# Final norm of a hybrid decoder layer on Trainium2: the last six expert rows summed on TensorE, the norm of block 1 done bank by bank

## Chip, core and metric

One core of one Trainium2 chip runs the whole kernel. The metric is the device time of one execution in microseconds (us). The engines are named as in the profile: PE (TensorE), DVE (VectorE), ACT (ScalarE), POOL (GpSimd, which issues the gathers here) and SP (which issues the other transfers).

## What is computed

One decoder layer in float32 on 256 tokens of width 2048: a token mixer, a cross-attention and a retrieval step, each followed by a layer norm. The change touches the end of the last step alone:

```python
def one_block(args):
    xb, eb, gb = args
    h = jax.nn.gelu(jnp.einsum('td,ted->te', xb, expert_u[eb]), approximate=False)
    return jnp.einsum('te,ted->td', gb * h, expert_v[eb])

h = layer_norm(ALPHA * h + ff, ln3_g[l], ln3_b[l])

def layer_norm(x, g, b):
    mu = jnp.mean(xf, axis=-1, keepdims=True)
    var = jnp.mean(jnp.square(xf - mu), axis=-1, keepdims=True)
    return ((xf - mu) * lax.rsqrt(var + LN_EPS) * g + b).astype(x.dtype)
```

Each token has 128 experts (8 heads of 16). For expert e the token's row of `peer_u` gives a dot product with h; its gelu times the gate is the weight of the token's row of `peer_v` in the sum `ff`. The norm of alpha*h + ff is the output.

## The kernel before

The 256 tokens are two blocks of 128, one token on each of the 128 partitions. Steps s = 0 to 127 are the experts of block 0, s = 128 to 255 (`NE` = 128, `TB` = 2) those of block 1. For each step POOL gathers one row of `peer_u` ("U", s) and one of `peer_v` ("V", s) for every token, 128 x 2048 float32 (1 MB) each, into a ring of row buffers. The order of all 512 gathers is the list `ARRIVALS`, and `row_buffers` gives each its buffer; both are fixed when the program is built. The list ends U 254, V 250, U 255, V 251, V 252, V 253, V 254, V 255.

DVE makes the dot product of each U row (`dot`, L1613). ACT makes the gelu and the weight (`weigh_row`, L1568 and L1569). A V row is then added in one of two ways, and `on_vector(s)` says which. On DVE, `add_row` (L1623) adds weight times row to `sums[tb]` in the SBUF, which begins as alpha*h. On PE, ACT writes the weights onto the diagonal of a 128 x 128 matrix (L1574, one of four slots of `diag`, in turn), and four matrix products of 128 x 512 (L1143) add diag times row to the four PSUM banks `Y`: `B` for block 0, `PJ` for block 1. From s = 192 on, odd steps go to DVE and even ones to PE. `v_used` counts the rows that PE has used up, `v_summed` those of DVE; a slot of `diag` is written again only when its row is used up.

When all rows of a block are in, `last_norm` on DVE adds the banks to `sums[tb]` and takes the statistics (L2056, L2057, L2058), subtracts the mean and multiplies by the gain (L2062), waits for ACT's root (L1593), takes its reciprocal (L2064), and applies it and the shift (L2067). Each quarter of 512 columns that is done counts up `fin_done`, and SP sends it out (L584). For block 0 this happens inside the stream of rows, at s = 144; for block 1 it is the end of the program. The gain `fin_g` and shift `fin_b` were spread over the partitions earlier: `spread_row` on PE (L913) multiplies a constant column of 1/128 by one row of the vector, which lies on a single partition (`VECTOR_AT`: 0 and 64, or 32 and 96), and ACT copies the banks out times 128 (L1388).

Of the kernel before, what the change touches and what calls it, by code (L numbers as in the profile page):

```python
# [49 lines left out]
SOON = 78  # L50
GATED = 118
BEGUN = 12
VECTOR_AT = ((0, 64), (32, 96))
SCORES = SLOTS + 2 * RING
OPEN, SHUT = 46, 18
# [95 lines left out]
def on_vector(s):  # L151

    if s < SOON:
        return True
    return s % 2 == 1 if s >= NE + 64 else s % 3 == 2


# [105 lines left out]
def trunk_layer(nc, x_tok, x_cols, mem_cols, units, const, hits, rel_bias, lb_logits, hg_norm, ln2_cols, kv_g, ik_g, ik_b,  # L263
# [3 lines left out]
    with ExitStack() as ctx:  # L267
# [104 lines left out]
        cmax, cneg, csum, crec = (inside(small, 132 + n, 1) for n in range(4))  # L372
        ln2_g, ln2_b = inside(small, 136, KT), inside(small, 152, KT)
        warm = inside(small, 168, 1)
        g8 = inside(small, 176, 8)

        PS = ctx.enter_context(nc.psum_tensor("PS", [P, 8, 512], F32))
# [90 lines left out]
        vec_in, lnrow_ps, lnrow_sb = (sem(n) for n in ("vec_in", "lnrow_ps", "lnrow_sb"))  # L468
        gh_done, diag_done = sem("gh_done"), sem("diag_done")
        var3_done, root3_done, fin_done = sem("var3_done"), sem("root3_done"), sem("fin_done")  # L470

        block = ctx.enter_context(nc.Block())

# [2 lines left out]
        def _(sp):  # L476
# [101 lines left out]
            sp.wait_ge(h_final, 2)  # L578
            load_vectors(2)
            for tb in range(TB):  # L580
                done = acc if tb == 0 else fin_x
                for c in range(4):
                    sp.wait_ge(fin_done, 4 * tb + c + 1)
                    sp.dma_start(out[tb][:, c * 512:(c + 1) * 512], done[:, c * 512:(c + 1) * 512]).then_inc(out_done, 16)  # L584
# [3 lines left out]
        @block.gpsimd  # L588
        def _(pool):
            nc.gpsimd.memset(eps_ln, LN_EPS).then_inc(eps_set, 1)  # L590
            nc.gpsimd.memset(eps_rms, RMS_EPS).then_inc(eps_set, 1)
            pool.dma_start(lbr, lb_logits).then_inc(row_in, 16)
            pool.dma_start(hgn, hg_norm).then_inc(row_in, 16)
            pool.dma_start(inside(small, 136, 2 * KT), ln2_cols).then_inc(ln2c_in, 16)
            pool.dma_start(row_kv, kv_g.partition_broadcast(P)).then_inc(norm_rows_in[0], 16)
            pool.dma_start(row_ikg, ik_g.partition_broadcast(P)).then_inc(norm_rows_in[0], 16)
            pool.dma_start(row_ikb, ik_b.partition_broadcast(P)).then_inc(norm_rows_in[0], 16)
            pool.dma_start(table[0:32, 0:384], hits).then_inc(rb_in, 16)
            pool.dma_start(table[0:32, 384:400], rel_bias).then_inc(rb_in, 16)
            pool.wait_ge(evac_done, evacuated(0, "F", 2))  # L600
            pool.dma_start(mem_t, mem_cols).then_inc(mem_in, 16)

            pool.wait_ge(rb_sb, 1)
            for n in range(UPM):
                pool.wait_ge(evac_done, evacuated(0, "CK", n))
                pool.dma_start(rb_scratch[:, n * 16:(n + 1) * 16, :],  # L606
                               table[0:16, 512:896].unsqueeze(1).to_broadcast([16, 16, 384])).then_inc(rb_out, 16)
            pool.dma_start(H0, x_tok[:, 0:D]).then_inc(xtok_in[0], 16)
            pool.dma_start(kc_scratch, kc_t).then_inc(kept_out, 16)

            for n in range(2):
                if n:
                    pool.wait_ge(h_done, 1)
                else:
                    pool.wait_ge(mixb_done, 4)
                pool.dma_start(ln_g[0], ln_rows[2 * n].partition_broadcast(P)).then_inc(ln_in[0], 16)  # L616
                pool.dma_start(ln_b[0], ln_rows[2 * n + 1].partition_broadcast(P)).then_inc(ln_in[0], 16)
                if n == 0:

                    pool.wait_ge(evac_done, evacuated(0, "CV", UPM - 1))  # L620
                    for b in range(2):
                        pool.dma_start(vc_scratch.rearrange("p (m b x) -> p b m x", m=MEM_HEADS, b=2)[:, b],
                                       vc_t.rearrange("p (b m x) -> p b m x", b=2, m=MEM_HEADS)[:, b]).then_inc(kept_out, 16)


            pool.wait_ge(kept_out, 48)
            pool.wait_ge(co_ps, MEM_HEADS)

            def gather(kind, s):

                tb, e = divmod(s, NE)
                b, _, before = ROWS[kind, s]
                if kind == "U" and e % PK == 0:
                    pool.wait_ge(chosen, s // PK + 1)
                if before is None:
                    if b == SCORES:
                        pool.wait_ge(chosen, PEER_HEADS)
                    elif b >= SLOTS:

                        pool.wait_ge(proj_done, max(p for p in range(LOADS) if p % RING == (b - SLOTS) // 2) + 1)  # L640
                elif before[0] == "U":
                    pool.wait_ge(dot_done, before[1] + 1)
                elif on_vector(before[1]):
                    pool.wait_ge(v_summed, summed_to(before[1]))
                else:
                    pool.wait_ge(v_used, used_to(before[1]))
                nc.gpsimd.indirect_dma_start(  # L647
                    out=rows[b], out_offset=None, in_=peer_u if kind == "U" else peer_v,
                    in_offset=bass.IndirectOffsetOnAxis(ap=experts[tb][:, e:e + 1], axis=0),
                ).then_inc(row_landed[b], 16)  # L650

            for kind, s in ARRIVALS:
                gather(kind, s)
# [3 lines left out]
        def _(pe):  # L657
# [472 lines left out]
            for s in range(SOON, TB * NE):  # L1130
                tb, e = divmod(s, NE)
                Y = PJ if tb else B
                if s == NE - 16:
                    spread_row(5, PJ)
                if s == NE:
                    pe.wait_ge(lnrow_sb, 24)
                if not on_vector(s):
                    n = used_to(s)
                    b, nth, _ = ROWS["V", s]
                    pe.wait_ge(diag_done, n)  # L1140
                    pe.wait_ge(row_landed[b], 16 * (nth + 1))
                    for c in range(4):
                        ins = mm(Y[c], diag[:, n % 4 * P:(n % 4 + 1) * P], rows[b][:, c * 512:(c + 1) * 512],  # L1143
                                 start=n == first_used[tb], stop=False, skip_group_check=True)
                    ins.then_inc(v_used, 1)


        @block.scalar
        def _(act):
# [28 lines left out]
            def norms(tb):  # L1178
# [3 lines left out]
                if tb == 0:  # L1182
                    act.wait_ge(lbd_done, 1)
                    mark(fn(lbr, lbr, ACT.Exp), lbe_done, 1)
                    act.wait_ge(eps_set, 2)
                mark(fn(cn, ckv, ACT.Square, accum_out=ss), ss_done, tb + 1)
                chain.link(fn(rs0, ss, ACT.Ln, scale=1.0 / 256, bias=eps_rms))
                mark(fn(rs0, rs0, ACT.Exp, scale=-0.5), rn_done, 2 * tb + 1)
# [401 lines left out]
                weigh_row(s)  # L1590
            load_root()
            act.wait_ge(var3_done, 2)
            mark(fn(rs3, mv3[:, 1:2], ACT.Sqrt, bias=eps_ln), root3_done, 2)  # L1593


        @block.vector
        def _(dve):
# [451 lines left out]
                turn(4)  # L2049
            assert at[0] == LATE  # L2050

            def last_norm(tb, banks, done):

                parts = [sums[tb][:, c * 512:(c + 1) * 512] for c in range(4)]
                for c in range(4):
                    link(v.tensor_tensor(parts[c], parts[c], banks[c], ALU.add))  # L2056
                    link(v.bn_stats(stats[:, 48 + 6 * c:54 + 6 * c], parts[c]))  # L2057
                mark(v.bn_aggr(mv3, stats[:, 48:72]), var3_done, tb + 1)  # L2058
                dve.wait_ge(lnrow_sb, 24)
                for c in range(4):  # L2060
                    cols = slice(c * 512, (c + 1) * 512)
                    link(v.scalar_tensor_tensor(done[:, cols], parts[c], mv3[:, 0:1], fin_g[:, cols], ALU.subtract, ALU.mult))  # L2062
                dve.wait_ge(root3_done, tb + 1)
                link(v.reciprocal(rs3, rs3))  # L2064
                for c in range(4):
                    cols = slice(c * 512, (c + 1) * 512)
                    mark(v.scalar_tensor_tensor(done[:, cols], done[:, cols], rs3, fin_b[:, cols], ALU.mult, ALU.add),  # L2067
                         fin_done, 4 * tb + c + 1)

            for kind, s in ARRIVALS[LATE:]:  # L2070
                if kind == "U":
                    dot(s)
                    k, more = divmod(s - NE, 6)
                    if more == 1 and k + 3 < PEER_HEADS:
                        choose(1, k + 3)
                else:
                    if s == GATED + 8:
                        weigh(1)
                    if s == NE + PK:
                        dve.wait_ge(v_used, used_to(NE - 1))  # L2080
                        last_norm(0, B, acc)
                    if on_vector(s):
                        add_row(s)
            dve.wait_ge(v_used, used_to(TB * NE - 1))
            last_norm(1, PJ, fin_x)
# [1 line left out]
def columns(a):  # L2087

# [66 lines left out]
```

## Time and profile before

| what | us |
|---|---|
| median of three runs | 3007.34 (3007.17 to 3008.66) |
| the profiled execution, its own time | 3007.34 |
| its span, first to last instruction | 3005.5 |
| last instruction of DVE ends, from the span's start | 3002.61 |
| PE busy in the span | 2532.1 |
| DVE busy in the span | 1459.7 |

The span is the time between the first and the last instruction that the profiler recorded; 1.84 us of the execution's own time lie outside it. All later places are given in us from the span's start. PE's matrix products in float32 show as two instructions each, so four products are "x8" in a row. PEld is the loading of their weights. The granted clock is TensorE's, as a share of 2.4 GHz.

### The profile page before, as it was taken

To read this page: it belongs to the slowest core of one execution; us is meant where nothing else is said; L and a number is where in the kernel's file an instruction comes from. 1 tells how busy PE (TensorE), PEld (TensorE's weight loads), DVE (VectorE), ACT (ScalarE), POOL (GpSimd) and SP (SyncE) were. 2 spreads that over 40 slices of the span, in tenths; PEclk is the share of its full clock that TensorE was granted. 3 is DMA by queue.
4 is the path that set the end of the run, shared out by engine and by line. 5 is a ranking of instruction groups with operands and counts; after the bars stand their busy time and mean duration, and the time that the engine had idled before them with its cause. 6 is when DMAs were issued, how large, how long until landed. Compare 5 with 4: busy or idle time off the path is not lost. (4 is left out here: it accounts for less than half of the span.)

```text
span 3005.5 us, 39080 instructions
## 1 busy us (share of the span) xinstructions
PE 2532.1 (84%) x16840; PEld 2162.1 (72%) x16840; DVE 1459.7 (49%) x1853; ACT 435.9 (15%) x955; POOL 825.2 (27%) x543
## 2 busy tenths in 40 slices
PE   8998999999999999899987898679787666665554
PEld 7998999999899899888987888578662222222221
DVE  0123401010151065886435555645699856556666
ACT  1121100021011011211100220011110112111110
POOL 0000000000000011333312333324257665655662
PEclk9999999999999999999999999889888887887877
DMA  8775577777847789999999999999999999999997
GB/s 332 268 296 201 195 305 294 288 301 271 331 158 285 260 351 425 424 423 422 424 424 423 415 418 399 422 408 423 404 422 422 421 422 422 422 422 422 422 422 302
DMA packets 126315, 1090.26 MB, mean 363 GB/s; under 512 B 13480, under 2 KB 22232, under 8 KB 28224
## 3 DMA queue, kind: packets, MB, share of 16 engines
q1 hardware_dynamic: 49696, 535.83, 45.1%
q0 software_dynamic: 76448, 551.94, 44.3%
q8 instruction: 133, 2.18, 0.3%
q14 instruction: 38, 0.31, 0.0%
HBM read 1078.28 MB, written 9.44 MB: 362 GB/s over the span
## 5 line engine op out<-in xcount | busy, mean ns | idle before, releaser
L682 PE MATMUL PS<-arena 128*128 128x128 f32 (+1 forms) x12672 | 1634.5, 291 | 61.3 <-DMA arena<-units 36.9
L682 PEld LDWEIGHTS PS<-arena 128*128 128x128 f32 x12672 | 1576.0, 194 | 117.0 <-issue 34.2
L1613 DVE CUSTOM_DVE_ANT_0 arena<-arena 128x2048 f32<-128x2048 f32 x256 | 586.8, 2292 | 324.7 <-DMA arena<-peer_u,arena 315.9
L1143 PE MATMUL PS<-arena 128*128 128x512 f32 x864 | 486.8, 723 | 281.1 <-DMA arena<-peer_v,arena 264.5
L647 POOL DMA_INDIRECT arena<-peer_u,arena x256 | 404.6, 1581 | 745.3 <-DVE arena L1613 401.3
L1143 PEld LDWEIGHTS PS<-arena 128*128 128x128 f32 x864 | 194.0, 233 | 573.8 <-issue 525.4
L647 POOL DMA_INDIRECT arena<-peer_v,arena x256 | 405.9, 1586 | 481.7 <-DVE arena L1623 170.0
L1623 DVE SCALAR_TENSOR_TENSOR arena<-arena 128x2048 f32<-128x2048 f32 x148 | 348.1, 2352 | 134.3 <-DMA arena<-peer_v,arena 130.6
L1160 ACT ACTIVATE arena<-PS 128x512 f32<-128x512 f32 (+3 forms) x154 | 79.4, 516 | 1220.1 <-PE PS L682 957.9
L716 PE MATMUL PS<-arena 128*128 128x128 f32 x1792 | 204.7, 277 | 12.4 <-ACT arena L1282 12.4
L716 PEld LDWEIGHTS PS<-arena 128*128 128x128 f32 x1792 | 203.4, 194 | 14.1 <-ACT arena L1282 13.0
L1574 ACT ACTIVATE arena<-arena 128x128 f32<-128x128 f32 x108 | 43.4, 402 | 496.4 <-PE PS L1143 495.8
L616 POOL DMA_DIRECT2D arena<-ln_rows x2 | 1.3, 641 | 370.8 <-DVE arena L2004 370.8
L762 PE MATMUL PS<-arena 128*128 128x128 f32 x166 | 29.8, 317 | 86.6 <-DVE arena L1892 28.0
L1827 DVE TENSOR_TENSOR arena<-arena 128x1024 f32<-128x1024 f32 x64 | 78.4, 1225 | 31.7 <-PE PS L716 23.5
L762 PEld LDWEIGHTS PS<-arena 128*128 128x128 f32 x166 | 22.6, 163 | 90.7 <-issue 37.8
L1883 DVE TENSOR_TENSOR arena<-PS,arena 128x512 f32<-128x512 f32 x12 | 8.3, 692 | 151.6 <-PE PS L865 122.9
L606 POOL DMA_DIRECT2D rb_scratch<-arena x8 | 4.5, 568 | 224.8 <-ACT arena L1160 224.8
L1899 DVE SCALAR_TENSOR_TENSOR arena<-arena 128x512 f32<-128x512 f32 x16 | 11.1, 692 | 104.3 <-ACT arena L1160 104.1
L1945 DVE TENSOR_REDUCE arena<-PS 128x1 f32<-128x256 f32 x8 | 3.4, 425 | 103.4 <-PE PS L939 103.4
L1743 DVE TENSOR_TENSOR arena<-PS,arena 128x512 f32<-128x512 f32 x8 | 5.5, 692 | 84.4 <-ACT arena L1207 84.4
L1838 DVE TENSOR_TENSOR arena<-PS,arena 128x128 f32<-128x128 f32 x48 | 14.0, 292 | 63.7 <-PE PS L716 63.2
(199 smaller groups left out, 1166.4 us busy)
## 6 DMA issues: line engine op xcount, KB each, us to landing
arena<-units SPq DMA_DIRECT2D x243, 2048.0 KB, 10.8
arena<-w_ukv SPq DMA_DIRECT2D x16, 512.0 KB, 12.9
arena<-ln_rows POOLq DMA_DIRECT2D x4, 1024.0 KB, 18.8
arena<-peer_u,arena POOLq DMA_INDIRECT x256, 24.8
arena<-peer_v,arena POOLq DMA_INDIRECT x256, 24.1
rb_scratch<-arena POOLq DMA_DIRECT2D x8, 384.0 KB, 8.6
arena<-rb_scratch SPq DMA_DIRECT2D x12, 256.0 KB, 12.9
arena<-units SPq DMA_DIRECT2D x4, 512.0 KB, 8.7
```

Source lines behind the costliest of these rows:

```text
L647: nc.gpsimd.indirect_dma_start(out=rows[b], out_offset=None, in_=peer_u if kind == "U" else peer_v, in_offset=bass.IndirectOffsetOnAxis(ap ...
L682: ins = mm(bank[:, first:first + rhs.shape[1]], lhs, rhs, start=k == 0, stop=k == KT - 1)
L716: ins = mm(bank[:, 0:P], lhs, rhs, start=start and k == 0, stop=k == KT // 2 - 1, skip_group_check=True)
L762: return nc.tensor.transpose(dst, src, ident)
L1143: ins = mm(Y[c], diag[:, n % 4 * P:(n % 4 + 1) * P], rows[b][:, c * 512:(c + 1) * 512], start=n == first_used[tb], stop=False, skip_group_ ...
L1160: mark(fn(dst, src, how, scale=scale), evac_done, evacuated(tb, name, j))
L1574: mark(fn(diag[:, n % 4 * P:(n % 4 + 1) * P], ident, ACT.Copy, scale=gh), diag_done, n)
L1613: mark(v.tensor_tensor_reduce(rows[b], rows[b], h_tok[tb], 1.0, 0.0, ALU.mult, ALU.add, dots[tb][:, e:e + 1]), dot_done, s + 1)
L1623: mark(v.scalar_tensor_tensor(sums[tb], rows[b], gates[tb][:, e:e + 1], sums[tb], ALU.mult, ALU.add), v_summed, summed_to(s))
L1827: mark(v.tensor_tensor(dst, a, b, how), w_summed, 4 * n + i + 1)
L1838: mark(v.tensor_tensor(kv_place(name, j, f, t), bank[:, 0:P], part, ALU.add), combined, 3 * n + i + 1)
L1899: link(v.scalar_tensor_tensor(cols, cols, ALPHA, yz[j % 2], ALU.mult, ALU.add))
```

## The change

Steps 250 to 255 all go to PE (`CLOSING` = 250), so that DVE's last added row is V 249. Ahead of step 253 (`JOINED`) PE adds DVE's sums of block 1 to the banks `PJ` by four products with the identity, and puts shift/128 into the banks `B` by four products of a single partition. DVE's norm of block 1 (`norm_last`) reads the banks `PJ` directly, takes the statistics of each bank as it is finished, and makes (x - mean) times gain into `fin_x`. The root is taken by ACT of 128 squared times (variance + eps), and DVE's reciprocal of it is rstd/128. ACT puts that on a diagonal (L1623 of the kernel after), PE multiplies it into `fin_x` on top of the shift in `B`, and ACT copies the banks out times 128 into `sums[1]`, from where SP sends them. `norm_first` is the old norm for block 0, written in place.

```diff
+CLOSING = TB * NE - 6
+JOINED = TB * NE - 3
...
     if s < SOON:
         return True
+    if s >= CLOSING:
+        return False
     return s % 2 == 1 if s >= NE + 64 else s % 3 == 2
...
             for tb in range(TB):
-                done = acc if tb == 0 else fin_x
+                done = sums[tb]
...
+            nc.gpsimd.memset(eps_wide, float(np.float32(LN_EPS)) * P * P).then_inc(eps_set, 1)
...
+                if s == JOINED:
+
+                    pe.wait_ge(v_summed, summed_to(CLOSING))
+                    for c in range(4):
+                        mm(PJ[c], ident, sums[1][:, c * 512:(c + 1) * 512], start=False, stop=False, skip_group_check=True)
+
+                    pe.wait_ge(fin_done, 4)
+                    for c in range(4):
+                        at = slice(VECTOR_AT[1][c // 2], VECTOR_AT[1][c // 2] + 1)
+                        mm(B[c], mean_m[at, :], row_vectors[2][c % 2][at, :], start=True, stop=False, skip_group_check=True)
...
-                    ins.then_inc(v_used, 1)
+                        if s == TB * NE - 1:
+                            ins.then_inc(end_sums, 1)
+                    if s < TB * NE - 1:
+                        ins.then_inc(v_used, 1)
+
+            pe.wait_ge(end_diag, 1)
+            for c in range(4):
+                pe.wait_ge(end_scaled, c + 1)
+                mm(B[c], diag[:, 0:P], fin_x[:, c * 512:(c + 1) * 512], start=False, stop=True,
+                   skip_group_check=True).then_inc(end_ps, 1)
...
-            mark(fn(rs3, mv3[:, 1:2], ACT.Sqrt, bias=eps_ln), root3_done, 2)
+            mark(fn(rs3, mv3[:, 1:2], ACT.Sqrt, scale=float(P * P), bias=eps_wide), root3_done, 2)
+            act.wait_ge(end_rec, 1)
+            act.wait_ge(v_used, used_to(TB * NE - 2))
+            fn(diag[:, 0:P], ident, ACT.Copy, scale=rs3).then_inc(end_diag, 1)
+            for c in range(4):
+                act.wait_ge(end_ps, c + 1)
+                fn(sums[1][:, c * 512:(c + 1) * 512], B[c], ACT.Copy, scale=float(P)).then_inc(fin_done, 1)
...
+            def norm_last():
+
+                for c in range(4):
+                    dve.wait_ge(end_sums, c + 1)
+                    link(v.bn_stats(stats[:, 48 + 6 * c:54 + 6 * c], PJ[c]))
+                mark(v.bn_aggr(mv3, stats[:, 48:72]), var3_done, 2)
+                for c in range(4):
+                    cols = slice(c * 512, (c + 1) * 512)
+                    v.scalar_tensor_tensor(fin_x[:, cols], PJ[c], mv3[:, 0:1], fin_g[:, cols],
+                                           ALU.subtract, ALU.mult).then_inc(end_scaled, 1)
+                    if c == 0:
+                        dve.wait_ge(root3_done, 2)
+                        v.reciprocal(rs3, rs3).then_inc(end_rec, 1)
...
-            dve.wait_ge(v_used, used_to(TB * NE - 1))
-            last_norm(1, PJ, fin_x)
+            norm_last()
```

The end of DVE's program before, from its last dot product (L1613) on; L1623 are the additions of V 251, V 253 and V 255:

```order
L1613 ISA arena 128x1
L1623 SCALAR_TENSOR_TENSOR arena<-arena 128x2048 [waits row_landed11,gh_done,dot_done]
L1623 SCALAR_TENSOR_TENSOR arena<-arena 128x2048 [waits row_landed5,gh_done,v_summed]
L1623 SCALAR_TENSOR_TENSOR arena<-arena 128x2048 [waits row_landed7,gh_done,v_summed]
L2056 TENSOR_TENSOR arena<-arena,PS 128x512 [waits v_used,v_summed]
L2057 BN_STATS arena<-arena 128x6 [waits dve_chain]
...
L2058 BN_AGGR arena<-arena 128x2 [waits dve_chain]
L2062 SCALAR_TENSOR_TENSOR arena<-arena 128x512 [waits lnrow_sb,var3_done]
L2062 SCALAR_TENSOR_TENSOR arena<-arena 128x512 [waits dve_chain] x3
L2064 RECIPROCAL arena<-arena 128x1 [waits root3_done,dve_chain]
L2067 SCALAR_TENSOR_TENSOR arena<-arena 128x512 [waits dve_chain]
L2067 SCALAR_TENSOR_TENSOR arena<-arena 128x512 [waits fin_done] x3
```

And after, from the same dot product (now L1646) on:

```order
L1646 ISA arena 128x1
L2106 BN_STATS arena<-PS 128x6 [waits end_sums,dot_done]
L2106 BN_STATS arena<-PS 128x6 [waits end_sums,dve_chain] x3
L2107 BN_AGGR arena<-arena 128x2 [waits dve_chain]
L2110 SCALAR_TENSOR_TENSOR arena<-PS,arena 128x512 [waits var3_done]
L2114 RECIPROCAL arena<-arena 128x1 [waits root3_done]
L2110 SCALAR_TENSOR_TENSOR arena<-PS,arena 128x512 x3
```

The three additions, the four additions of the banks and the four last passes have left DVE, and only the first of the four subtractions stands ahead of the reciprocal.

The end of PE's program before, with the rows V 252 and V 254:

```order
L1143 MATMUL PS<-arena 128x512 [waits row_landed4,diag_done]
L1143 MATMUL PS<-arena 128x512 x3
L1143 MATMUL PS<-arena 128x512 [waits row_landed6,diag_done]
L1143 MATMUL PS<-arena 128x512 x3
L267 UNCONDITIONAL_BRANCH
```

And after, from V 251 (buffer 11) on:

```order
L1161 MATMUL PS<-arena 128x512 [waits row_landed11,diag_done]
L1161 MATMUL PS<-arena 128x512 x3
L1161 MATMUL PS<-arena 128x512 [waits row_landed4,diag_done]
L1161 MATMUL PS<-arena 128x512 x3
L1149 MATMUL PS<-arena 128x512 [waits v_summed]
L1149 MATMUL PS<-arena 128x512 x3
L1154 MATMUL PS<-arena 128x512 [waits fin_done]
L1154 MATMUL PS<-arena 128x512 x3
L1161 MATMUL PS<-arena 128x512 [waits row_landed5,diag_done]
...
L1161 MATMUL PS<-arena 128x512 [waits row_landed7,diag_done]
L1161 MATMUL PS<-arena 128x512 x3
L1171 MATMUL PS<-arena 128x512 [waits end_scaled,end_diag]
L1171 MATMUL PS<-arena 128x512 [waits end_scaled] x3
```

Where two groups of four products stood behind V 250, there are now eight: the five rows V 251 to V 255, the joining of the sums (L1149), the shift (L1154), and the last products (L1171).

## Rows read from the trace of the kernel before

**Rows 1.** The page: span, and shares of PE and of the transfers in 40 slices
```profile
span 3005.5 us, 39080 instructions
...
PE   8998999999999999899987898679787666665554
...
DMA  8775577777847789999999999999999999999997
```

**Rows 2.** The chain that ended last, in order of time: start, us, what
```profile
2961.35 26.20 DMA arena<-peer_v,arena
...
2987.67 2.36 DVE arena L1623
...
2990.05 0.70 DVE arena L2056
...
2995.13 0.71 DVE arena L2057
...
2995.86 0.28 DVE arena L2058
...
2996.16 0.76 DVE arena L2062
...
2999.30 0.18 DVE arena L2064
```

**Rows 3.** Timeline of the end: start, us, engine, line, [idle before <- releaser]
```profile
2967.88 2.35 DVE L1623 SCALAR_TENSOR_TENSOR arena<-arena 128x2048 f32<-128x2048 f32 x1 [2.67 <-DMA arena<-peer_v,arena]
...
2972.86 3.67 PE L1143 MATMUL PS<-arena 128*128 128x512 f32 x8 [1.09 <-DMA arena<-peer_v,arena]
...
2977.81 2.35 DVE L1623 SCALAR_TENSOR_TENSOR arena<-arena 128x2048 f32<-128x2048 f32 x1 [0.16 <-DMA arena<-peer_v,arena]
...
2980.31 8.80 PE L1143 MATMUL PS<-arena 128*128 128x512 f32 x16 [3.78 <-DMA arena<-peer_v,arena]
...
2996.22 0.30 ACT L1593 ACTIVATE arena<-arena 128x1 f32<-128x1 f32 x1 [16.43 <-DVE arena L2058]
...
2999.50 3.11 DVE L2067 SCALAR_TENSOR_TENSOR arena<-arena 128x512 f32<-128x512 f32 x4
3000.28 2.69 SPq L584 DMA_DIRECT2D out<-arena  x4
```

**Rows 4.** Timeline of the weight loads of one long stretch, first and last of 23
```profile
2524.12 0.19 PEld L1143 LDWEIGHTS PS<-arena 128*128 128x128 f32 x1 [0.24 <-issue]
...
2533.56 0.19 PEld L1143 LDWEIGHTS PS<-arena 128*128 128x128 f32 x1 [0.24 <-issue]
```

**Rows 5.** Timeline of PE about one spreading of a vector
```profile
2367.85 1.99 PE L913 MATMUL PS<-arena 1*128 1x512 f32 x8
2369.77 3.70 PE L1143 MATMUL PS<-arena 128*128 128x512 f32 x8
```

**Rows 6.** Groups of ACT and DVE by form: count, busy us, mean ns
```profile
L1574 ACT ACTIVATE arena<-arena 128x128 f32<-128x128 f32 x108 | 43.4, 402 | 496.4 <-PE PS L1143 495.8
...
L1388 ACT ACTIVATE arena<-PS 128x512 f32<-128x512 f32 x24 | 12.4, 603 | 18.2 <-PE PS L913 18.2
...
L2056 DVE TENSOR_TENSOR arena<-arena,PS 128x512 f32<-128x512 f32 x8 | 5.5, 687 | 0.3
```

**Rows 7.** Timeline: ACT and PE take over from one another
```profile
2902.33 3.67 PE L1143 MATMUL PS<-arena 128*128 128x512 f32 x8 [1.66 <-DMA arena<-peer_v,arena]
...
2906.10 0.40 ACT L1574 ACTIVATE arena<-arena 128x128 f32<-128x128 f32 x1 [3.34 <-PE PS L1143]
```

**Rows 8.** Stretches about V 252, PE's L1143 alone: PE busy, PEld busy, PEclk
```profile
2976.60:2980.30 3.70, 0.00 (x0) 0.02 (x1) 1.00 0.98 410
...
2981.10:2984.60 3.50, 3.50 (x5) 1.35 (x4) 0.52 0.23 91
```

**Rows 9.** Timeline of PE after pauses of 2.2 to 2.9 us, three of ten
```profile
2222.08 16.27 PE L1143 MATMUL PS<-arena 128*128 128x512 f32 x32 [2.74 <-DMA arena<-peer_v,arena]
...
2680.14 8.80 PE L1143 MATMUL PS<-arena 128*128 128x512 f32 x16 [2.28 <-DMA arena<-peer_v,arena]
...
2797.96 3.67 PE L1143 MATMUL PS<-arena 128*128 128x512 f32 x8 [2.38 <-DMA arena<-peer_v,arena]
```

**Rows 10.** Timeline of PE after pauses under 2 us, first of 21
```profile
2274.55 3.67 PE L1143 MATMUL PS<-arena 128*128 128x512 f32 x8 [1.30 <-DMA arena<-peer_v,arena]
```

More of the change, by code:

```diff
@@ L374, in trunk_layer @@
         warm = inside(small, 168, 1)
+        eps_wide = inside(small, 169, 1)
         g8 = inside(small, 176, 8)
@@ L470, in trunk_layer @@
         var3_done, root3_done, fin_done = sem("var3_done"), sem("root3_done"), sem("fin_done")
+        end_sums, end_scaled, end_rec, end_diag, end_ps = (
+            sem(n) for n in ("end_sums", "end_scaled", "end_rec", "end_diag", "end_ps"))
         block = ctx.enter_context(nc.Block())
@@ L1184, in norms @@
                     mark(fn(lbr, lbr, ACT.Exp), lbe_done, 1)
-                    act.wait_ge(eps_set, 2)
+                    act.wait_ge(eps_set, 3)
                 mark(fn(cn, ckv, ACT.Square, accum_out=ss), ss_done, tb + 1)
@@ L2050, in _, with norm_first @@
             assert at[0] == LATE
-            def last_norm(tb, banks, done):
-                parts = [sums[tb][:, c * 512:(c + 1) * 512] for c in range(4)]
+            def norm_first():
+                parts = [acc[:, c * 512:(c + 1) * 512] for c in range(4)]
                 for c in range(4):
-                    link(v.tensor_tensor(parts[c], parts[c], banks[c], ALU.add))
+                    link(v.tensor_tensor(parts[c], parts[c], B[c], ALU.add))
                     link(v.bn_stats(stats[:, 48 + 6 * c:54 + 6 * c], parts[c]))
-                mark(v.bn_aggr(mv3, stats[:, 48:72]), var3_done, tb + 1)
+                mark(v.bn_aggr(mv3, stats[:, 48:72]), var3_done, 1)
                 dve.wait_ge(lnrow_sb, 24)
@@ L2061, in last_norm @@
                     cols = slice(c * 512, (c + 1) * 512)
-                    link(v.scalar_tensor_tensor(done[:, cols], parts[c], mv3[:, 0:1], fin_g[:, cols], ALU.subtract, ALU.mult))
-                dve.wait_ge(root3_done, tb + 1)
+                    link(v.scalar_tensor_tensor(parts[c], parts[c], mv3[:, 0:1], fin_g[:, cols], ALU.subtract, ALU.mult))
+                dve.wait_ge(root3_done, 1)
                 link(v.reciprocal(rs3, rs3))
@@ L2066, in last_norm @@
                     cols = slice(c * 512, (c + 1) * 512)
-                    mark(v.scalar_tensor_tensor(done[:, cols], done[:, cols], rs3, fin_b[:, cols], ALU.mult, ALU.add),
-                         fin_done, 4 * tb + c + 1)
+                    mark(v.scalar_tensor_tensor(parts[c], parts[c], rs3, fin_b[:, cols], ALU.mult, ALU.add), fin_done, c + 1)
+            def norm_last():
[10 more added lines that the diff above has]
+                        v.reciprocal(rs3, rs3).then_inc(end_rec, 1)
             for kind, s in ARRIVALS[LATE:]:
@@ L2080, in _ @@
                         dve.wait_ge(v_used, used_to(NE - 1))
-                        last_norm(0, B, acc)
+                        norm_first()
                     if on_vector(s):
                         add_row(s)
-            dve.wait_ge(v_used, used_to(TB * NE - 1))
-            last_norm(1, PJ, fin_x)
+            norm_last()
 def columns(a):
```

## The prediction, as put on record

> **What bounds the kernel now.** The page first: in the slices behind the middle the transfers are busy in 9 tenths throughout and PE falls to 5 or 4 tenths at the end [rows 1]. So the last stage waits for gathered rows, and an engine counts only where its work comes after a row has landed. The chain of waits shows the exact end: a transfer until 2987.55, DVE's addition of V 255, and then nothing but DVE's norm, which ends at 2999.50 + 3.11 = 3002.61 [rows 2, 3]. From the addition's end at about 2990.03 this norm takes 12.6 us. SP's last issue follows, and the span closes 2.89 us after DVE's end, at 3005.5 [rows 1, 3]. The timeline tells who has room before that. Consecutive transfers land about 2.5 us apart (V 251 is taken up at 2977.81, V 252 at 2980.31) [rows 3]. DVE adds a row in 2.35 us, just inside that spacing; PE had every second row only. The reader is to see that PE's 3.67 us for a row [rows 3] is longer than the spacing.
>
> **The change, part by part.** The rows that land before V 251 are treated as before, so I begin there.
>
> *PE's price for one row.* Over a long stretch at the full clock 23 weight loads go from 2524.12 to 2533.56, 22 steps of 0.429 us [rows 4]. A row is eight instructions: 3.43 us, and 0.24 more before the last result of a run is out, since one row alone shows 3.67 [rows 3]. The join has the same shape (four products 128x128 by 128x512 in float32): 3.43 us.
>
> *The shift.* Its four products have one partition. The same operation stood at 2367.85 and the next row began at 2369.77 [rows 5]: 1.92 us, not 3.43. The products of partition 32 and of partition 96 evidently overlap.
> "TensorEngine Tiling (Array Packing)" of the Trainium skill (Key Properties) says that changing the tiling mode drains the engine. A drain on the way in and on the way out would cost at most the 0.24 us tail twice, and the sum would be 0.5 us longer. The trace has 8 such products inside 1.92 us from start to next start, whatever drain there was, so I keep 1.92.
>
> *The backlog.* PE ends V 250 at 2972.86 + 3.67 = 2976.53 [rows 3] and can begin V 251 when it lands; DVE's start at 2977.81 [rows 3] and PE's usual 0.03 us later give 2977.84. From there it never waits again: five rows and the join are 6 x 3.43 = 20.58, the shift 1.92, sum 22.50, and the last bank is complete 0.24 later, at **3000.58**. The row V 255, landed at about 2987.6 [rows 2], then waits nearly 10 us for its turn. ACT's diagonals don't slow this: that of V 255 needs V 251 used up, at about 2981.3. The wait for DVE's sums is free too, since V 249 is added by 2967.88 + 2.35 = 2970.23 [rows 3], and the wait for block 0's norm is far back. DVE has nothing to do in this time.
>
> *The new tail.* Handing over from PE to ACT took 0.10 us (2902.33 + 3.67 to 2906.10) [rows 7]; I take that for each change of engine, as from DVE to ACT's root (2996.12 to 2996.22) [rows 2, 3]. Statistics of banks 0 to 2 are taken while PE is still on the later banks (0.73 a bank against 0.86). Behind the last bank: 0.10, statistics 0.73, their joining 0.30 (starts 2995.13, 2995.86, 2996.16) [rows 2], the first subtraction 0.79 (a quarter of 2999.30 - 2996.16) [rows 2], with ACT's root of 0.30 us hidden behind it [rows 3], the reciprocal 0.16, handing over 0.10, the diagonal 0.40 [rows 6], handing over 0.10: PE begins its last products **2.68** behind the backlog. At the full clock they take 3.67; DVE's other three subtractions, at 0.79 each, stay ahead of them at 0.86. Then 0.10 and ACT's copy of the last bank, 0.60 [rows 6]: 7.05 in all, against 12.6 before. So the norm itself is 5.5 us shorter.
> The statistics and the subtraction now read PSUM, where no row shows these two operations at 512 columns. The nearest row is the old addition with one operand in PSUM: 0.69 us [rows 6], as long as the statistics from SBUF. I take nothing; the bounds are 0 and 0.2 us.
> "Perfetto Trace Analysis" of the Trainium skill (Optimizing Scalar/DVE Operations) gives DVE about 60 ns of access overhead on SBUF and 125 ns on PSUM. An estimate by that page is 0.13 us more for the two instructions on the path.
>
> *Small things.* One more memset at the program's start is 0.1 us on POOL ahead of loads that the first products don't need; they wait for SP's. Block 0's norm has the same instructions, in place. SP still sends four quarters, the last behind the last mark, so 2.89 stays.
>
> *Sum at the full clock.* The last mark comes at 3000.58 + 7.05 = 3007.63 instead of 3002.61: **+5.0 us**.
>
> *The clock.* PE now pauses 2.68 us before its last products. In the pause before V 252 (3.78 us) the granted clock was still 1.00; soon after the restart it fell to the lower level, 1.2 of 2.4 GHz (0.52 over 3.50 us), and the 16 instructions took 8.80 us [rows 3, 8] instead of 16 x 0.429 + 0.24 = 7.10: a loss of 1.7. After pauses under 2 us a row of eight always took 3.67, 21 of 21 (first at 2274.55, last at 2972.86) [rows 3, 10]. After pauses of 2.2 to 2.9 us, from 2222.08 to 2797.96, eight of ten stretches show the loss and two don't [rows 9]. So the backlog, behind a pause of 1.3 us, should run at the full clock, and the last products probably not. They last only 3.4 us, so part of the slow time can miss them: I take 1.4 of bounds 0 and 1.7. That makes **+6.4 us**. The profiled execution's time is the median itself, 3007.34, so the forecast is 3007.34 + 6.4 = 3013.7.
> "TensorE: Matmul & The Clock Gate" of the Trainium skill (Part 1) has the throttled level as the default and activity as what releases it; the trace agrees, in that the loss follows pauses and no dense stretch shows one once it is fast.
>
> **The rivals.** A: *the forecast*, last products partly at the lower clock, 3013.1 to 3014.2, 48%.
> B: *the full clock to the end.* For it: two of ten such pauses, and 22 us of dense work ahead of this one, where the ten had a row or two. +5.0, 3012.3, 38%.
> C: *the clock falls once more ahead of the last products*, because V 250 or V 251 stands differently to the slow time that follows V 248's long pause. Against it are the 21 rows above. Another 1.7 on the path: +8.1, 3015.4, 10%.
> D, on the other side: *PE keeps pace with the landings*. If PE's starts were bound by the landings and not by its own products, V 255 would end at 2987.7 + 3.67 = 2991.4, the last mark stand at 2998.4, and the kernel take 3003.1, 4.2 us less. It decides at a backlog that ends at 3002.61 - 7.05 = 2995.56: the 22.5 us from V 251 on would have to shrink to 17.5. The only thing for it is that one of the seven groups, the shift, does overlap; the rows V 252 and V 254 ran back to back at the full price [rows 3]. 4%.
>
> **How the numbers follow.** A measurement of this kernel can tell about 0.2% from no change, 6.0 us. A lies on the slower side of that in most of its width (41 of its 48%), B on the near side (34 of 38%), C beyond it. Slower by over 0.2%: 0.41 + 0.04 + 0.10 = 0.55. Within: 0.07 + 0.34 = 0.41. Faster: 0.04. The range goes from B less 0.9 (hand-overs that overlap, and the 1.5 us by which the three runs of before differ) to C plus 0.2: 3011.4 to 3015.6; it leaves out D and the far edges.
>
> **What the profile after would show.** PE without a gap of over 0.3 us from about 2977.8 to 3000.6, 56 instructions, the eight of the shift in about 1.9 us; DVE idle from its last dot product (about 2977.6) until PE's first finished bank near 2998; the first statistics at about 2998; ACT's diagonal about 2.2 us behind PE's last bank; the last products in 3.7 us (B) or over 4.5 (A); DVE's subtractions ahead of each of them. Wrong would be the forecast if PE's starts in the backlog were spaced by landings (D), or if a slow stretch stood inside the backlog (C). Half a microsecond in the tail already moves the time over the bound of 0.2%, so sign and size are surer than the side of the bound.

## The result, and the profile after

The changed kernel takes 3014.7 us in the median of 19 runs (3011.96 to 3017.75); the kernel before, run beside it on the same chips, 3008.57 us (3006.8 to 3013.7). The ratio is 1.0017, with a 95% interval of 1.0011 to 1.0023: slower by 0.17%, 5.1 us, and somewhere between 3.3 and 6.9 us; the two medians by themselves lie 6.1 us apart, inside that interval. The interval leaves out "no change", so the kernel is slower. It doesn't leave out either side of the 0.2% that the prediction took as its bound. The profiled execution took 3015.72 us with a span of 3013.9.

The chain of waits of the kernel after, in order of time (start, us, what), shows who sets the end now:

```profile
2955.70 23.96 DMA arena<-peer_v,arena
2979.66 0.14 issue
2979.79 7.10 PE PS L1161 x16
2986.90 3.43 PE PS L1149 x8
2990.33 1.92 PE PS L1154 x8
2992.25 10.51 PE PS L1161 x24
...
3002.86 0.71 DVE arena L2106
...
3003.59 0.27 DVE arena L2107
...
3003.89 0.75 DVE arena L2110
...
3004.79 0.41 ACT arena L1623
...
3005.25 5.16 PE PS L1171 x8
3010.40 0.02 issue
3010.43 0.60 ACT arena L1626
```

Before, the chain went from a landing through 2.36 us of DVE (V 255) into the norm [rows 2]. Now it leaves the transfers at 2979.66, with V 251, and stays with PE for 23 us. The last row lands about 10 us later and isn't in the chain at all: nobody waits for it.

The timeline of the same end, in which the last field is what ended the idle time before the row:

```profile
2979.79 7.10 PE L1161 MATMUL PS<-arena 128*128 128x512 f32 x16 [1.30 <-DMA arena<-peer_v,arena]
2986.73 3.60 PE L1149 MATMUL PS<-arena 128*128 128x512 f32 x8
2990.26 1.99 PE L1154 MATMUL PS<-arena 1*128 1x512 f32 x8
2992.18 10.57 PE L1161 MATMUL PS<-arena 128*128 128x512 f32 x24
...
3000.28 0.70 DVE L2106 BATCH_NORM_STATS2 arena<-PS 128x6 f32<-128x512 f32 x1 [20.67 <-PE PS L1161]
...
3002.86 0.70 DVE L2106 BATCH_NORM_STATS2 arena<-PS 128x6 f32<-128x512 f32 x1 [0.16 <-PE PS L1161]
...
3004.56 0.15 DVE L2114 RECIPROCAL arena<-arena 128x1 f32<-128x1 f32 x1
...
3005.25 5.14 PE L1171 MATMUL PS<-arena 128*128 128x512 f32 x8 [2.50 <-ACT arena L1623]
```

DVE stands idle for 20.67 us, waiting for PE, where it used to add three rows (the first of them stands in [rows 3], the last in [rows 2]). The last products take 5.14 us instead of the 3.67 of a row at the full clock [rows 3], behind a pause of 2.50. The busy times by stretch give the clock (columns: PE, PEld, DVE, ACT, POOL busy, then PEclk, share of the transfers, GB/s):

```profile
2990.00:3000.00 10.00, 10.00 (x27) 4.23 (x27) 0.00 (x0) 0.00 (x0) 0.00 (x0) 1.00 0.00 0
...
3006.00:3008.00 2.00, 2.00 (x4) 0.70 (x3) 0.68 (x2) 0.60 (x1) 0.00 (x0) 0.50 0.00 0
```

1.00 in the backlog, 0.50 (1.2 GHz) in the last products.

To compare ends, I count from the take-up of V 251 to the end of the span; up to V 250 the kernels run the same work. Before: 2977.81 to 3005.5, 27.7 us. After: 2979.79 to 3013.9, 34.1 us, so 6.4 more. The other 2.0 us by which the two spans differ (8.4 in all) arose before V 251, where its place wanders: it lay between 2976.9 and 2983.9 in the executions below.

### The profile page after: what moved, and what is told of

Read it like the earlier page. It is cut to its first block and busy times, and to the rows that moved or that the text cites. A ratio compares the mean times of both kernels' runs of the same rounds, so it can differ in the third digit from the quotient of the medians.

```text
span 3013.9 us, 39178 instructions
## 1 busy us (share of the span) xinstructions
PE 2544.1 (84%) x16888; PEld 2166.4 (72%) x16888; DVE 1446.5 (48%) x1842; ACT 440.1 (15%) x963; POOL 828.1 (27%) x544
## 5 line engine op out<-in xcount | busy, mean ns | idle before, releaser
L1646 DVE CUSTOM_DVE_ANT_0 arena<-arena 128x2048 f32<-128x2048 f32 x256 | 586.8, 2292 | 352.3 <-DMA arena<-peer_u,arena 344.2
L655 POOL DMA_INDIRECT arena<-peer_u,arena x256 | 396.9, 1550 | 751.2 <-DVE arena L1646 415.7
L655 POOL DMA_INDIRECT arena<-peer_v,arena x256 | 416.5, 1627 | 475.1 <-DVE arena L1656 169.9
L1656 DVE SCALAR_TENSOR_TENSOR arena<-arena 128x2048 f32<-128x2048 f32 x145 | 341.0, 2352 | 128.0 <-DMA arena<-peer_v,arena 124.6
```

Source lines behind the costliest of these rows:

```text
L655: nc.gpsimd.indirect_dma_start(out=rows[b], out_offset=None, in_=peer_u if kind == "U" else peer_v, in_offset=bass.IndirectOffsetOnAxis(ap ...
L1646: mark(v.tensor_tensor_reduce(rows[b], rows[b], h_tok[tb], 1.0, 0.0, ALU.mult, ALU.add, dots[tb][:, e:e + 1]), dot_done, s + 1)
L1656: mark(v.scalar_tensor_tensor(sums[tb], rows[b], gates[tb][:, e:e + 1], sums[tb], ALU.mult, ALU.add), v_summed, summed_to(s))
```

## Experiments

All stretches are from the take-up of V 251 to the end of the span, one profiled execution each; the ratio is to the kernel before on the same chips, with its interval, from 11 or 12 runs of the kernel and 33 or 35 of the one before (19 and 19 for "after"). An interval is some 5 us wide (4 for "after"): the ratios bear out the order of the kernels, but a difference of 1 or 2 us between two of them rests on one stretch each.

| kernel | V 251 at | span | stretch | ratio |
|---|---|---|---|---|
| before | 2977.81 | 3005.5 | 27.7 | |
| after | 2979.79 | 3013.9 | 34.1 | 1.0017 (1.0011 to 1.0023) |
| rows alone | 2978.23 | 3011.2 | 33.0 | 1.0020 (1.0011 to 1.0029) |
| norm alone | 2982.45 | 3008.1 | 25.7 | 1.0001 (0.9992 to 1.0010) |
| join ahead of V 250 | 2981.55 | 3012.4 | 30.9 | 1.0008 (0.9999 to 1.0016) |
| shift in the pause | 2976.93 | 3009.2 | 32.3 | 1.0012 (1.0003 to 1.0020) |
| shift twice | 2978.46 | 3012.8 | 34.3 | 1.0017 (1.0009 to 1.0026) |
| full shift in the pause | 2981.57 | 3012.8 | 31.2 | 1.0009 (1.0000 to 1.0018) |
| V 255 in quarters | 2980.37 | 3006.4 | 26.0 | 0.9991 (0.9982 to 1.0000) |
| quarters, full shift | 2980.75 | 3005.2 | 24.5 | 0.9990 (0.9981 to 0.9999) |

**The rows alone.** The kernel before, with one rule more:

```diff
     if s < SOON:
         return True
+    if s >= TB * NE - 6:
+        return False
     return s % 2 == 1 if s >= NE + 64 else s % 3 == 2
```

> The kernel before with one part of the change alone: the rows V 250 to V 255 all go to PE, while the joining of the sums and the whole norm stay with DVE as before. Measured from the take-up of V 251 to the end of the span, the kernel before took 27.7 us and the changed one 34.1. Theory 1 (PE's backlog costs the time, the new norm gives some back): five rows at 3.43 are 17.15, plus 0.24 and a hand-over of 0.10, then the old norm's 12.6 and 2.9 to the end of the span: 33.0 us, 5.3 more than before, with PE without a gap from V 251 on. Theory 2 (the rows cost nothing, the new norm is what is slow): about 27.7.

Measured: 33.0 us. Its timeline has the five rows as one block:

```profile
2978.23 17.41 PE L1145 MATMUL PS<-arena 128*128 128x512 f32 x40 [1.30 <-DMA arena<-peer_v,arena]
...
2995.74 0.69 DVE L2058 TENSOR_TENSOR arena<-arena,PS 128x512 f32<-128x512 f32 x1 [17.70 <-PE PS L1145]
```

40 instructions in 17.41 us, as 5 x 3.43 + 0.24 says, and DVE waits for their end. Theory 2 is out: giving the last rows to PE alone costs 5.3 us of the stretch, and the ratio (6.0 us, 3.3 to 8.7) agrees.

**The norm alone.** The rows divided as before, the join behind DVE's last addition, and the old join ahead of s = 253 left out; the shift products keep their place there. The kernel after, with:

```diff
-    if s >= CLOSING:
-        return False
...
+            pe.wait_ge(v_summed, summed_to(TB * NE - 1))
+            for c in range(4):
+                mm(PJ[c], ident, sums[1][:, c * 512:(c + 1) * 512], start=False, stop=False,
+                   skip_group_check=True).then_inc(end_sums, 1)
             pe.wait_ge(end_diag, 1)
```

> The changed kernel with the rows divided as before (V 251, V 253 and V 255 on DVE, V 252 and V 254 on PE), the join moved behind DVE's last addition, and the new norm: the norm's part of the change alone. Counted from the take-up of V 251: V 255 is taken up at 9.9 us, added at 12.2, joined by 16.0, last products from 18.5, and 0.7 us for the copy and 2.9 to the span's end behind them. Theory 1 (the norm gains, PE's backlog loses): 25.7 us at the full clock, 27.2 with a slow stretch in the last products, against 27.7 before, so 0.5 to 2.0 us faster than before. Theory 2 (the new norm is itself the loss): 33 or more.

Measured: 25.7 us, 2.0 less than before. The new norm is no loss, even with the join's 3.7 us on the path:

```profile
2992.29 2.35 DVE L1651 SCALAR_TENSOR_TENSOR arena<-arena 128x2048 f32<-128x2048 f32 x1 [2.58 <-DMA arena<-peer_v,arena]
2994.70 3.70 PE L1161 MATMUL PS<-arena 128*128 128x512 f32 x8 [0.54 <-DVE arena L1651]
...
3000.90 3.70 PE L1166 MATMUL PS<-arena 128*128 128x512 f32 x8 [2.50 <-ACT arena L1618]
```

Here the last products ran at the full clock (3.70 us) behind the same pause of 2.50, so such a pause doesn't bring the fall of the clock every time; what decides it is not shown. The ratio can't tell this kernel from the one before; its interval holds the 2.0 us (0.9993) as well as none.

**The join ahead of V 250.** Its four products and the wait for V 249's sum moved from s = 253 to s = 250.

> The changed kernel, but PE adds DVE's sums to the banks ahead of V 250 instead of ahead of V 253. DVE's last row, V 249, is added by then. Theory 1: PE's gaps before V 250 and V 251 (1.1 and 1.3 us by the trace of before, 2.15 and 1.3 by that of after) take up the join's 3.43 us wholly or in part, so the stretch from V 251 to the end shrinks by 2.4 to 3.4 us, from 34.1 to 30.7 to 31.7, and PE's work from V 250 on stays one block. Theory 2 (PE's amount of work isn't what sets the end): no change, 34.1.

Measured: 30.9 us, at the short end of what was expected. The gaps ahead of V 250 and V 251 took the join in. Its chain:

```profile
2969.14 5.41 PE PS L1161 x8
2974.55 3.43 PE PS L1148 x8
2977.98 3.43 PE PS L1161 x8
2981.42 0.13 issue
2981.55 7.10 PE PS L1161 x16
```

V 248, the join (L1148), V 250 and V 251 follow one another on PE with no wait for a landing between them. So it is PE's amount of work behind the gaps that sets the end, by 3.2 us here; the last products took 5.28 us in this execution.

**The shift in the pause.** The four products L1154 are taken from their place ahead of V 253 and stand behind V 255:

```diff
+            pe.wait_ge(fin_done, 4)
+            for c in range(4):
+                at = slice(VECTOR_AT[1][c // 2], VECTOR_AT[1][c // 2] + 1)
+                mm(B[c], mean_m[at, :], row_vectors[2][c % 2][at, :], start=True, stop=False, skip_group_check=True)
             pe.wait_ge(end_diag, 1)
```

> The changed kernel, but the four shift products stand behind V 255 instead of ahead of V 253, so they run in PE's pause of 2.49 us before the last products. Theory 1: the backlog ends 1.92 us earlier, the shift is hidden in the pause, and as PE now stands idle only some 0.5 us, the clock stays at the upper level in the last products (3.67 instead of 5.14 us): 34.1 - 1.9 - 1.5 = 30.7 us from V 251 to the end. Rival (the lower clock has another cause than the pause): 32.2.

Measured: 32.3 us, the rival's number. The shift's 1.92 us left the path as expected, but the clock didn't stay up. Timeline:

```profile
2997.70 1.99 PE L1167 MATMUL PS<-arena 1*128 1x512 f32 x8
...
3000.27 5.40 PE L1171 MATMUL PS<-arena 128*128 128x512 f32 x8 [0.58 <-ACT arena L1623]
```

PE is idle for only 0.58 us, and the last products still take 5.40. After pauses under 2 us no row had ever done that [rows 10]. So the pause as the timeline shows it isn't the whole cause.

**The shift twice.** The same products at their old place and in the pause.

> The changed kernel with the four shift products twice: at their place, and once more in the pause behind V 255, where they write the same values again. It adds work and takes nothing out of the backlog, so it shows the clock alone. Theory 1 (the pause lets the clock fall): last products 3.67 us instead of 5.14, the stretch from V 251 to the end 34.1 - 1.5 = 32.6 us. Rival (another cause): 34.1, or more if the added products delay the last ones.

Measured: 34.3 us, the last products again 5.40 behind 0.58 us of idle time. In this execution, work of this kind in the pause changed nothing in the clock. My expectation fell here too.

**A full shift in the pause.** The shift again moved behind V 255, but made by products of all 128 partitions. They read the shift that is already spread (`fin_b`), so the factor 128 is dropped from ACT's root and copy (not shown here):

```diff
+            for c in range(4):
+                mm(B[c], mean_m, fin_b[:, c * 512:(c + 1) * 512], start=True, stop=False, skip_group_check=True)
             pe.wait_ge(end_diag, 1)
```

> The changed kernel with the shift in PE's pause behind V 255 and made by products of all 128 partitions (1/128 times the shift that is already spread over the partitions), 3.43 us instead of 1.92; the factor 128 is dropped from the root and the copy. With the shift of one partition in that pause the clock still fell and the last products took 5.40 us. Theory A (a pause lets the clock fall, and products of one partition don't count as work for it): now no pause and no slow stretch, last products 3.7 us, 31.3 us from V 251 to the end. Theory B (the clock falls at that place for another reason, such as the weights changing or the place in the program): last products over 5 us, 32.8 us.

Measured: 31.2 us, the number of theory A, with 1.5 us more shift work than in the kernel with the shift in the pause and yet 1.0 us less. This kernel differs in two things, the kind of the products and their length, which leaves PE no idle time at all. PE's stretches show the clock at 1.00 through all of it:

```profile
3002.20:3005.70 3.50, 3.50 (x10) 1.54 (x9) 3.27 (x8) 0.70 (x2) 0.00 (x0) 1.00 0.00 0
3005.70:3009.30 3.60, 3.57 (x9) 1.31 (x7) 0.63 (x1) 1.79 (x3) 0.00 (x0) 1.00 0.26 97
```

**V 255 in quarters**, and **quarters with a full shift.** The norm's part alone, and DVE adds V 255 by quarters, each joined as it is done. In the first of the two kernels the four one-partition shift products move to PE's gap behind V 250, and the last pause stays empty. In the second, two full-size shift products stand in that gap and two in the last pause, again without the factor 128. The lines that both share:

```diff
+                if s == TB * NE - 1:
+                    for c in range(4):
+                        cols = slice(c * 512, (c + 1) * 512)
+                        v.scalar_tensor_tensor(sums[tb][:, cols], rows[b][:, cols], gates[tb][:, e:e + 1], sums[tb][:, cols],
+                                               ALU.mult, ALU.add).then_inc(end_added, 1)
+                    return
...
             for c in range(4):
+                pe.wait_ge(end_added, c + 1)
                 mm(PJ[c], ident, sums[1][:, c * 512:(c + 1) * 512], start=False, stop=False,
                    skip_group_check=True).then_inc(end_sums, 1)
```

> As the kernel of the norm's part alone, with two more moves: DVE adds V 255 in four quarters of 512 columns, and PE joins each quarter as it is done; the shift products stand in PE's gap ahead of V 251. Counted from the take-up of V 251: last quarter added at 13.0 us, last join complete at 14.5, last products from 17.0. Theory 1: 24.3 us at the full clock, 25.7 with a slow stretch in the last products, against 27.7 before. If the join of quarters doesn't overlap with DVE's additions: 25.7 to 27.2.

> The kernel that adds V 255 in quarters, with the shift made by products of all 128 partitions: two of the four in PE's gap ahead of V 251, two in the pause behind the last join. Theory A (full products in the pause keep the clock up): last products 3.7 us, 24.3 us from V 251 to the end, 3.4 less than before. Theory B: last products over 5 us, 25.7.

Measured: 26.0 us with last products of 5.40, and 24.5 us with last products of 3.70, 0.3 and 0.2 us above what was worked out. The second, on the timeline:

```profile
2990.59 2.74 DVE L1655 SCALAR_TENSOR_TENSOR arena<-arena 128x512 f32<-128x512 f32 x4 [2.58 <-DMA arena<-peer_v,arena]
2991.88 3.60 PE L1160 MATMUL PS<-arena 128*128 128x512 f32 x8
...
2995.31 1.88 PE L1163 MATMUL PS<-arena 128*128 128x512 f32 x4
...
2997.97 3.70 PE L1167 MATMUL PS<-arena 128*128 128x512 f32 x8 [0.78 <-ACT arena L1619]
```

The join starts while DVE is at the quarters and ends about 2 us behind them. This kernel has the lowest ratio: 0.9990 of before (0.9981 to 0.9999), 3006.72 against 3009.58 us, about 3 us less. The ratios don't tell it from the first (0.9991).

**Four more executions for the clock.** One execution with each filling of the pause could be chance, so each kind was run again, the first and third and fourth with kernels from above, the second as the quarters with the one-partition shift in the pause. Each ran once (3012.18, 3011.49, 3012.99 and 3010.17 us, the kernel before beside them 3011.67), so they give stretches and no ratios.

> A second look at the changed kernel with the shift of one partition in the pause. Where the clock's fall lands differs from execution to execution, so one look at each kernel doesn't settle what the shift's kind does. Theory A (products of one partition don't hold the clock): a slow stretch in the last products again, over 4.5 us, in most looks. Theory B (chance alone): as often 3.7 us as not.

> The kernel that adds V 255 in quarters, with the shift of one partition in the pause behind the last join. Theory A: last products over 4.5 us, and some 25.8 us from V 251 to the end. Theory B: 3.7 us and 24.4 as often as not.

> A second look at the changed kernel with the shift by products of all partitions in the pause. Theory A (full products hold the clock): last products 3.6 to 3.7 us, 31.2 us from V 251 to the end. Theory B (chance alone): over 4.5 us as often as not.

> A second look at the kernel that adds V 255 in quarters with two full shift products in the pause. Theory A: last products 3.7 us, 24.4 us from V 251 to the end. Theory B: over 4.5 us as often as not.

Their last products, in the order of the expectations:

```profile
3001.68 5.17 PE L1171 MATMUL PS<-arena 128*128 128x512 f32 x8 [0.57 <-ACT arena L1623]
...
3000.74 5.40 PE L1165 MATMUL PS<-arena 128*128 128x512 f32 x8 [0.58 <-ACT arena L1617]
...
3004.07 3.60 PE L1170 MATMUL PS<-arena 128*128 128x512 f32 x8
...
3001.12 3.70 PE L1167 MATMUL PS<-arena 128*128 128x512 f32 x8 [0.78 <-ACT arena L1619]
```

Last products, us, in all profiled executions:

| the pause holds | last products | over 4.5 us |
|---|---|---|
| nothing (2.5 to 2.6 us idle) | after 5.14, join ahead of V 250 5.28, quarters 5.40, norm alone 3.70 | 3 of 4 |
| one-partition products (0.6 idle) | 5.40, 5.40, 5.17, 5.40 | 4 of 4 |
| full products (0 or 0.8 idle) | 3.60, 3.70, 3.60, 3.70 | 0 of 4 |

The stretches were 32.1 and 31.2 us for the second executions with the shift in the pause, of one partition and full, 26.2 for the quarters with one partition and 24.4 for those with the full shift. Theory A held in all four.

PE's idle time doesn't sort the two lower groups: 0.78 us behind full products went with the full clock, twice, and 0.57 to 0.58 behind one-partition products with the fall. Nor does where the clock stood 30 to 38 us earlier, as far as the length of V 248's slow row tells it: 5.92, 6.06, 6.16 and 6.52 us ahead of full products, 5.96, 6.21, 6.43 and 6.70 ahead of one-partition ones.

At another place the kind of work did not decide. In the gap behind V 250, the first kernel in quarters held the clock over one-partition products and the second lost it over full ones, with about as much idle time:

```profile
2979.01 1.99 PE L1148 MATMUL PS<-arena 1*128 1x512 f32 x8
2982.85 3.67 PE L1155 MATMUL PS<-arena 128*128 128x512 f32 x8 [1.85 <-DMA arena<-peer_v,arena]
...
2979.29 1.88 PE L1147 MATMUL PS<-arena 128*128 128x512 f32 x4
2983.24 8.80 PE L1154 MATMUL PS<-arena 128*128 128x512 f32 x16 [2.07 <-DMA arena<-peer_v,arena]
```

The second execution of the latter shows 8.80 there too. The norm alone has nothing in this gap (3.77 us idle) and held the clock. The two kernels that held it are those with the shortest slow row of V 248, 5.07 us. In the other four executions with such a gap that row took 6.06 us or more and the clock fell, in two of them with nothing in the gap. So what is shown holds for the pause before the last products, which in those eight executions came behind 12 us or more of PE's work without a break.

## Why the prediction was right, point by point

- **What bounds the end.** Right. PE's backlog from V 251 on replaces the landings and DVE, and the row-only kernel shows it alone.
- **The backlog.** 22.7 us were forecast from V 251's start to the last bank; the chain gives 2979.79 to 3002.76, 23.0, with the clock at 1.00. A row is 3.43 and the shift 1.92, as forecast. The missing 0.2 are short delays where the next group begins: the join at 2986.73 and the shift at 2990.26, 3.53 apart instead of 3.43, and some 0.1 before the join.
- **The shift's overlap.** 1.92 us, as the row of before had it. The Trainium skill ("TensorEngine Tiling (Array Packing)", Key Properties) has TensorE drain when the tiling mode changes; beyond the 1.92 us, that is in the trace worth no more than the 0.1 us on the way in.
- **The new tail.** 2.68 us were forecast from the last bank to the last products, and it was 2.50: the reciprocal began 0.67 us behind the start of the first subtraction (3003.89 to 3004.56), not 0.79, and the hand-overs to and from ACT took 0.08 and 0.05 instead of 0.10. Reading PSUM cost nothing measurable: in the two chains the statistics take 0.71 us and the subtraction 0.75, against 0.71 and 0.76 from the SBUF [rows 2].
- **The clock.** Forecast as the likelier case, 1.4 us; 1.47 in the profiled execution (5.14 against 3.67). With an empty pause it is there in three executions of four. The stated cause, an idle PE, was too narrow: the fall also came when one-partition products filled the pause. What decides in the fourth case stays open.
- **The sum.** +6.4 us were forecast, +6.4 is what the stretch shows. That it fits to the tenth is partly luck: the backlog was 0.2 us longer and the tail 0.2 shorter than forecast, and this execution had the slow last products. Against the kernel with the rows alone (33.0) it is 1.1 us more: the join and the shift put 5.35 us into the backlog, and the new norm gives 4.2 of them back, which would be 5.7 at the full clock. The ratio says 5.1, the medians 6.1, between the rival with the full clock (5.0) and the forecast (6.4), which is where a mix of ends at either clock would lie; the interval holds both, so the runs don't tell the share of each.
- **The time.** 3013.7 us were forecast and 3014.7 measured, in the range of 3011.4 to 3015.6 but above the 3014.2 up to which A was to reach. The forecast started from 3007.34, the median of three runs; over 19 runs the kernel before takes 3008.57, 1.2 us more. So this points at the starting value and not at C.
- **The side of the 0.2%.** 0.55 went to slower by more than that, 0.41 to within. The measured ratio, 0.17%, is within, but its interval (0.11% to 0.23%) reaches over the bound, so neither is shown. The place of V 251, which wanders by several us from one execution to the next, was in no term of the sum. Why it wanders stays open; no run here was made for it.
- **The rivals.** C, one more fall of the clock ahead of the last products, is in none of the eight traces of kernels with this backlog. PE keeping pace (D) is excluded by the block of 40 instructions in 17.41 us.

## What to carry to other kernels

Before work is moved to an engine that "has room" by its share of busy time, compare its price for one unit with the spacing at which the units arrive: PE was slower per row (3.43 us) than the transfers (2.5), DVE (2.35) was not, so the rows had to stay divided. A shorter last chain (here 2.0 us by itself in one profiled execution, which the ratio can't tell from none) is worth taking apart from the change that it came with. And if TensorE has to wait a few microseconds before its last products, work of full size that has to be done anyway may pay twice in that pause, once by leaving the queue and once by the clock.

## What was not expected of the hardware

In the pause before the last products, matrix products of a single partition didn't keep TensorE's clock up. With four of them (1.92 us) there, PE's timeline is busy but for 0.6 us, and the clock still fell to 0.50 in the products behind, in four executions of four (5.17 to 5.40 us). Behind four or two products of 128 partitions in the same place it stayed at 1.00, in four of four (3.60 to 3.70). In the gap behind V 250 it went otherwise, so this is not shown as a rule for every pause. Together with the new norm and the join of V 255 in quarters, it made the end 3.2 us shorter than in the kernel before.
